# Paired attention core: two of five transposed chunks copied by ScalarE, behind its output copy, and three by VectorE

## The diff under test

ScalarE copies chunks 1 and 3 in place of chunk 3 alone, and does both after its output copy, where the copy of chunk 3 stood ahead of it. VectorE copies chunks 0 and 2, then 4; chunk 1 is gone from its order. The waits and the semaphore counts follow.

```diff
-        return turn(pair_s, ..., pa=n, pd=4 * n, pv=n, ...)
+        return turn(pair_s, ..., pa=2 * n, pd=3 * n, pv=n, ...)
...
-    COPIED = {0: ("pd", 1), 1: ("pd", 2), 2: ("pd", 3), 3: ("pa", 1), 4: ("pd", 4)}
+    COPIED = {0: ("pd", 1), 1: ("pa", 1), 2: ("pd", 2), 3: ("pa", 2), 4: ("pd", 3)}
...
-            if 1 <= t <= n:
-                act.activation(*pair_copy(act, s, t - 1, n, 3, PTx), ACT.Copy).then_inc(s.pa, 1)
             if t >= 2 and (t - 2) % per_out == per_out - 1:
                 act.wait_ge(s.pv, s.at.pv + t - 1)
                 output((t - 2) // per_out).then_inc(s.oa, 1)
+            if 1 <= t <= n:
+                for chunk in (1, 3):
+                    act.activation(*pair_copy(act, s, t - 1, n, chunk, PTx), ACT.Copy).then_inc(s.pa, 1)
...
             if before:
-                for chunk in range(3):
+                for chunk in (0, 2):
                     copy(t - 1, chunk)
```

More of the change, by code:

```diff
@@ L1605, in pair_turn @@
     def pair_turn(n, per_out=1):
-        return turn(pair_s, sc=3 * n, mx=3 * n, ex=3 * n, rw=3 * n, nr=3 * n, tr=5 * n, pa=n,
-                    pd=4 * n, pv=n, oa=n // per_out, od=n // per_out)
+        return turn(pair_s, sc=3 * n, mx=3 * n, ex=3 * n, rw=3 * n, nr=3 * n, tr=5 * n, pa=2 * n,
+                    pd=3 * n, pv=n, oa=n // per_out, od=n // per_out)
     row_mask = sems("row_mask", "zero ready")
@@ L1624, in pair_copied @@
         if by == "pa":
-            pe.wait_ge(s.pa, s.at.pa + t + n)
+            pe.wait_ge(s.pa, s.at.pa + 2 * t + n)
         else:
-            pe.wait_ge(s.pd, s.at.pd + 4 * t + n)
+            pe.wait_ge(s.pd, s.at.pd + 3 * t + n)
     def pair_free_pe(pe, s, t, sub):
@@ L1686, in pair_values_pe @@
     def pair_values_pe(pe, s, t, opens, PTx, value):
-        pe.wait_ge(s.pa, s.at.pa + t + 1)
-        pe.wait_ge(s.pd, s.at.pd + 4 * t + 4)
+        pe.wait_ge(s.pa, s.at.pa + 2 * t + 2)
+        pe.wait_ge(s.pd, s.at.pd + 3 * t + 3)
         for b in range(NC_):
```

## What the kernel has to compute

```
# fox mixer, 16 heads: scores plus a bias of cumulated log forget gates
s = einsum('bhqd,bhkd->bhqk', q_blk, k) * scale + cum_blk[..., None] - cum[:, :, None, :]
p = softmax(where(key_pos <= qpos, s, -inf));  o = einsum('bhqk,bhkd->bhqd', p, v)
# nsa mixer, 16 heads in 4 groups: a compressed, a selected and a window part, gated and summed
o = g0 * o_cmp + g1 * o_slc + g2 * o_win
```

## The kernel as it stood

| | us |
|---|---|
| runs | 2456.03 median (2455.6 to 2457.9) of 3 |
| profiled execution | 2455.93, span 2454.1 |
| TensorE busy | 2422.6 (99% of the span) |
| VectorE busy | 1423.8 (58%) |
| ScalarE busy | 974.2 (40%) |
| GpSimd busy | 215.7 (9%) |
| granted TensorE clock | 0.998 of full |

### Profiler output for the unedited kernel

One profiled execution on the slowest core, in us unless ns is written; L12 is line 12 of the kernel. 1 busy time (PEld: TensorE's weight loads), 2 busy tenths in 40 slices (PEclk: granted clock), 3 DMA queues, 4 the chain that ended last, 5 costly groups with the idle time before them and its releaser, 6 DMA issues.

```text
span 2454.1 us, 33608 instructions
## 1 busy us (share of the span) xinstructions
PE 2422.6 (99%) x11768; PEld 1938.9 (79%) x11768; DVE 1423.8 (58%) x2823; ACT 974.2 (40%) x1693; POOL 215.7 (9%) x342
## 2 busy tenths in 40 slices
PE   9999999999999999999999999899999999999999
PEld 7877787888887876788888787688887668888887
DVE  6765437777526347677752678746656864442432
ACT  4333424433313345434332434734335753431331
POOL 0000000000001014000000122300101640000000
PEclk9999999999999999999999999999999999999999
DMA  5222232333322320333333232042222003333323
GB/s 140 83 77 78 79 111 86 94 94 102 112 95 78 95 77 16 97 100 97 94 114 100 82 95 86 10 154 78 78 78 61 1 18 103 86 95 99 98 94 103
DMA packets 278506, 210.93 MB, mean 86 GB/s; under 512 B 12228, under 2 KB 234097, under 8 KB 278385
## 3 DMA queue, kind: packets, MB, share of 16 engines
q1 hardware_dynamic: 270465, 198.64, 27.3%
q10 hardware_dynamic: 7920, 10.70, 1.4%
HBM read 207.22 MB, written 2.10 MB: 85 GB/s over the span
## 4 chain that ended last, share of the span: by engine, by line
PE 47%; issue 7%; POOL 3%; POOLq 3%; DVE 2%; ACT 1%; DVEq 1%; ACTq 0%
PE PS L161 7%; PE PS L162 7%; PE PS L163 7%; PE PS L158 7%; PE PS L160 7%; PE PS L159 7%; POOLq L1820 2%; POOL PN L1818 2%; POOLq L2398 1%; POOL PB L1818 1%; PE PS L2486 1%; PE PS L1682 1%; PE PS L1691 1%; DVEq L2848 0%; POOL TK L2209 0%
## 5 line engine op out<-in xcount | busy, mean ns | idle before, releaser
L154 DVE TENSOR_TENSOR WL<-RAW,WH 128x1024 fp32r<-128x1024 f32 x352 | 431.4, 1226 | 704.2 <-ACT WH L149 697.7
L149 ACT ACTIVATE WH<-RAW 128x1024 fp32r<-128x1024 f32 x354 | 374.6, 1058 | 977.6 <-PE PS L160 545.1
L161 PE MATMUL PS<-XH,WH 128*128 128x512 f32 x1512 | 594.2, 393 | 3.4 <-DVE WL L568 1.6
L163 PE MATMUL PS<-XH,WL 128*128 128x512 f32 x1512 | 588.7, 389 | 0.0
L162 PE MATMUL PS<-XL,WH 128*128 128x512 f32 x1512 | 588.6, 389 | 0.0
L161 PEld LDWEIGHTS PS<-XH,WH 128*128 128x128 f32 x1512 | 283.9, 188 | 68.3 <-issue 4.0
L163 PEld LDWEIGHTS PS<-XH,WL 128*128 128x128 f32 x1512 | 283.8, 188 | 59.7
L162 PEld LDWEIGHTS PS<-XL,WH 128*128 128x128 f32 x1512 | 283.9, 188 | 58.2 <-issue 1.0
L158 PE MATMUL PS<-WH,XH 128*128 128x512 f32 x384 | 153.0, 398 | 2.5 <-DVE WL L154 2.3
L160 PE MATMUL PS<-WL,XH 128*128 128x512 f32 x384 | 150.4, 392 | 0.0
L159 PE MATMUL PS<-WH,XL 128*128 128x512 f32 x384 | 150.3, 391 | 0.0
(11 more groups left out here) (513 smaller groups left out, 3795.8 us busy)
## 6 DMA issues: line engine op xcount, KB each, us to landing
RAW<-in_ffn_w_up SPq DMA_DIRECT2D x88, 512.0 KB, 3.7
RAW<-in_w_in SPq DMA_DIRECT2D x60, 512.0 KB, 3.6
RAW<-in_ffn_w_down SPq DMA_DIRECT2D x44, 512.0 KB, 3.6
RAW<-in_sc_ssm_w_in SPq DMA_DIRECT2D x42, 512.0 KB, 3.7
RAW<-in_w_mlp_up SPq DMA_DIRECT2D x32, 512.0 KB, 3.9
RAW<-in_w_mlp_down SPq DMA_DIRECT2D x32, 512.0 KB, 3.6
RAW<-in_fox_w_in SPq DMA_DIRECT2D x24, 512.0 KB, 3.6
RAW<-in_sc_ssm_w_out SPq DMA_DIRECT2D x16, 512.0 KB, 3.6
```

The lines of the kernel that those rows point to most:

```text
L149: act.activation(WH[:, slot, :], RAW[:, slot, :], ACT.Copy).then_inc(hi_ready, 1)
L154: dve.tensor_tensor(WL[:, slot, :], RAW[:, slot, :], WH[:, slot, :], ALU.subtract).then_inc(lo_ready, 1)
L161: pe.matmul(o, wh, ah, start=first, stop=False)
L163: return pe.matmul(o, wl, ah, start=False, stop=last)
```

## Expected

TensorE was taken as the bound. Nsa stalls of 3.4 us plus fox's 1.7, openings and last turns cancelling, made 5.1 us on the profiled 2455.93, so 2461.0 us; range 2458.3 to 2465.

## Measured

The kernel needs nearly the same time, 0.25% more.

| | before | changed |
|---|---|---|
| median (range), 11 runs each | 2455.6 (2454.2 to 2458.1) | 2462.0 (2460.2 to 2463.3) |
| profiled execution | 2455.93, span 2454.1 | 2460.24, span 2458.5 |
| VectorE busy / ScalarE busy | 1423.8 / 974.2 | 1414.5 / 985.3 |

The changed kernel takes 1.0025 times as long, 95% interval 1.0016 to 1.0034: 6.4 us slower. A second comparison, on other executions, gave 2461.9 against 2456.0, ratio 1.0023 (1.0013 to 1.0033): 5.9 us. In that one an execution of each kernel was far slower than all others (3027 and 7076 us), and the ratio leaves both out.

The account below looks back on a forecast made before the run.

Parts of the forecast that it names:

- The bound and the slack: TensorE bounds the kernel; at an iteration's seam VectorE finishes chunk 1 0.35 us before the scores need it.
- The release: At seams with an output, TensorE is released 1.23 us after the accumulator's last read; 0.75 without an output.
- Iterations 13 and 14: Nsa pair with a weight conversion: 0.3 us, from a 0.52 stall partly taken back by the GpSimd wait.
- Fox, sharing: Fox iterations 2 to 5: a stall leaves ScalarE ahead, so two neighbours share 0.42 us; 0.84 in all.
- Fox iteration 6: Seam after fox's weight conversion: release 1.06 us later, second scores 0.89 later, 0.7 us counted in the sum.
- Iteration 7: Fox, the seam behind iteration 6: 0.2 us, ScalarE being late by about what TensorE is late.
- VectorE gains nothing: Each turn: one copy fewer on VectorE is worth nothing; chunk 4 starts 2.56 to 2.6 us after the transposes.
- Openings and last turns: Each stage: opening wait 0.1 us longer, last turn 0.1 shorter; +0.2 and -0.2 in all, cancelling.
- rival 2: Clock behind longer idle gaps: a new drop costs 1.5 us (2462.5), two give 2464, vanished old drop 2459.5; chance 0.20.

Follow-up runs that it names:

- output first: Kernel before with ScalarE's output copy ahead of its copy of chunk 3, VectorE keeping chunks 0, 1, 2 and 4: 2456.89 against 2455.76.
- chunks 3 and 4 in either place: Changed kernel with ScalarE copying chunks 3 and 4, VectorE 0, 1 and 2: 2456.41 with both behind the output copy, 2458.27 with both ahead of it.
- the opening order: Kernel before with turn 0 alone reordered, VectorE copying chunks 1, 3, 4, 2 and ScalarE 0: 2451.99 against 2455.70.
- the run with both: Chunks 3 and 4 on ScalarE ahead of its output copy, and in turn 0 VectorE copying 1, 3, 4, ScalarE 0, 2: 2453.95 against 2455.70 before.

## Review

### Why the prediction came out right, point by point

- **The bound and the slack** were right. The new waits are at the seams, for chunk 1 on ScalarE, in all seven places in nsa and none in the iterations without an output. The runs with other chunks and with one part alone show that this, and not the load of either engine, is the price.
- **The release** was mis-sized. I put 1.23 us after the last read; it is 1.29 (1939.59 to 1940.88). The 0.06 between a copy's end and the matmul, taken from one row of another attention, is 0.15 here, the upper bound; the copy takes 0.57 and not 0.60. So a seam in nsa costs 0.58 and, with slower scores behind it, 0.62 to 0.64 an output iteration (a pair takes 15.68 us, from 1906.62 to 1922.30, where it took 15.04) in place of 0.52: 3.7 and not 3.1 over six.
- **Iterations 13 and 14** cost 0.2 (15.69 and not 15.48 from transposes to transposes), I had 0.3.
- **Fox, sharing**: the direction was right and the size was not. Each seam is 0.29 late, 1.2 us over iterations 2 to 5, where I had 0.42 for two neighbours and 0.84 for the four. Alone, a seam would be 1.29 - 0.81 = 0.48 late. I let a stall of d leave ScalarE d ahead in the next iteration; it is 0.19 ahead (last read 1.33 us after the transposes' start, 938.10 - 936.77, and 1.52 before) of the 0.29. So of what I called free, "a delay of TensorE up to about half a us leaves VectorE's and ScalarE's next work where it was", a third was not; the later release did the rest.
- **Fox iteration 6**: the seam is 1.12 us late (1.06 predicted), 1.04 by the time of the next transposes, and the wait for GpSimd swallowed 0.26 of the stall ahead of it: 0.8 against the 0.7 of the sum. Iteration 7 costs 0.13, I had 0.2.
- **VectorE gains nothing**: right for the seams. But the copy of chunk 4 starts at 2.44 us after the transposes, outside the 2.56 to 2.6 that I gave as a sign: the copies of chunks 0, 2 and 4 start at 0.69, 1.57 and 2.44, so a chunk takes 0.44 and not 0.47. The next maximum is not where it was either, but 0.1 us earlier against the transposes (3.65 and not 3.75). It buys nothing, as TensorE is then at work.
- **Openings and last turns**: +0.1 each as said, and the last transposes take 2.29 and not 2.45 us, -0.16 each.
- **The clock** (rival 2): whether it falls behind the nsa opening is not decided by the change. It does in five of the eight profiles with a wait of about 2 us there (before, the changed one again, output first, chunks 3 and 4 in either place) and in none of the three with a shorter one. No seam brought a new fall in any of them. So it moves a single profile by 1.6 us, and may be a part of the 3.7 us that the opening order gave, of which the two waits account for 2.3; at the same granted clock the change costs as much as by the medians (above), so it is no part of the change's price.
- **Rule and runs**: the Trainium skill, "TensorEngine Tiling (Array Packing)", section PSUM Bottleneck, advises using both engines to empty PSUM. This case was split between both already. The runs bear the rule out only so far as the chunk given away is not the next one that TensorE waits for: +0.7 us with chunks 3 and 4, +6.4 with 1 and 3.

Sum of the terms: 5.1 predicted, 6.2 - 0.3 = 5.8 in the traces, and 6.4 and 5.9 by the medians. The 0.7 us that the traces show above the prediction are terms that were too small, 0.6 in nsa's six seams, 0.3 in fox's sharing and 0.1 in its iteration 6, less some that were too large, 0.1 each in iterations 13 and 14, iteration 7 and the last turns: in part, then, the errors cancelled. What the first comparison has above 5.8 is within its interval and not traced to any place.

### What to carry to other kernels

When copies out of PSUM are shared between two engines, give each chunk to the engine that is free when the chunk's bank is needed next: here one bank with 0.35 us of slack cost about 6 us when its copy moved behind an output on the other engine, and two other chunks with the same load cost 0.7. Look at what TensorE asks for first behind a long pause, too: copying those chunks first, in one turn of each stage, gave 3.7 us. An output copy that another engine waits for should not go behind chunk copies that nobody is waiting for: that order cost 2.6 us here, and the other 0.7.

### What the runs showed of the hardware that I had not expected

- A matmul that starts 0.04 us late cost about 0.15 us in all. Its weight load, which had a lead of 0.16 us over it, is the one that waits (0.17 us late) and has a lead of 0.03 left, and the scores behind it take 1.93 us in place of 1.82. Two kernels show it, in the output iterations of nsa.
- After an idle time of about 2 us the granted clock fell in five profiles of eight, in the same place of nearly the same program; after about 1.5 us, at fox's opening, it fell in none of these eight (granted clock 1.00 from 905 to 985 us). It also falls with no idle time ahead of it: from 1780 to 1850 us, where TensorE is busy 70.00 of 70.00 us in every profile, it is 0.98 in five of the eleven, 0.95 in five and 1.00 in one, and the time from fox's last transposes to nsa's first goes with it: 919.6 us with 0.98 (before), 920.5 with 0.95 (the changed kernel's second profile), 917.7 with 1.00 (the run with both). What decides it is not shown. The Trainium skill, "TensorE: Matmul & The Clock Gate", section HAM oscillation, says that idle gaps between groups of matmuls bring the lower clock back; these profiles agree in part: the same gap does it in one execution and not in the next, and a fall needs no gap.
